# Fifteen raw buffers for the query weights, and another order of the loads behind them

**Profile.** The page is one execution under the profiler, slowest core; times in us unless marked ns, Lnnn a source line. Parts: engine busy times, 40 slices in busy tenths (PEclk is TensorE's granted clock), DMA queues, the critical chain, the costliest instruction groups (busy, mean ns, idle before and its releaser), DMA issues.

```text
span 674.3 us, 8995 instructions; the slowest of 8 cores (665.8 to 674.3 us)
## 1 busy us (share of the span) xinstructions
PE 641.5 (95%) x3341; PEld 543.5 (81%) x3341; DVE 538.0 (80%) x649; ACT 399.4 (59%) x586; POOL 69.9 (10%) x68
## 2 busy tenths in 40 slices
PE   4999999999999699999999999999999999999993
PEld 2877777888878466878998898898999999997882
DVE  3788988999996577897978886885477987797976
ACT  3444445444556553536654544587997788788862
POOL 0321222950001100000000000000000000022000
PEclk9999999999999899999999999999999999999998
DMA  7999998999859870665456663547979999947992
GB/s 222 324 328 333 330 302 285 293 335 329 252 182 295 287 254 27 220 203 158 162 180 219 168 203 99 179 134 252 321 262 293 332 321 334 316 160 257 317 342 82
DMA packets 41693, 166.74 MB, mean 247 GB/s; under 512 B 5025, under 2 KB 5297, under 8 KB 31025
## 3 DMA queue, kind: packets, MB, share of 16 engines
q1 hardware_dynamic: 41186, 164.85, 75.4%
q10 hardware_dynamic: 464, 1.32, 0.5%
HBM read 165.09 MB, written 1.06 MB: 246 GB/s over the span
## 4 chain that ended last, share of the span: by engine, by line
PE 42%; DMA 23%; DVE 21%; ACT 9%; issue 3%; SPq 1%; POOL 0%; DVEq 0%; POOLq 0%; ACTq 0%
PE psA L1502 12%; DMA ada<-ada_T 11%; PE psA L1565 5%; PE psB L1528 5%; DMA x_cols_raw<-x_cols 4%; PE psA L1422 4%; DVE ada L1149 4%; PE psB L1422 4%; PE psA L1440 3%; DMA wq_raw<-w_q 3%; ACT x_cols_raw L736 3%; PE psB L1484 3%; PE psB L1633 2%; DVE ada_gate L1225 2%; DMA wv_raw<-w_vo 2%
## 5 line engine op out<-in xcount | busy, mean ns | idle before, releaser
L1149 DVE SCALAR_TENSOR_TENSOR ada<-ada,c_row 128x2048 f32<-128x2048 f32 x32 | 73.3, 2292 | 14.0 <-DMA ada<-ada_T 7.1
L719 ACT ACTIVATE wg_hi<-wg_raw 128x512 fp32r<-128x512 f32 x64 | 39.5, 627 | 62.4 <-PE psB L1528 52.7
L1565 PE MATMUL psA<-attn_T_lo,x_cols_hi 128*128 128x512 f32 x192 | 66.3, 345 | 0.0
L1565 PE MATMUL psA<-attn_T_hi,x_cols_hi 128*128 128x512 f32 x192 | 65.7, 342 | 0.6 <-DVE attn_T_lo L992 0.3
L664 ACT ACTIVATE wkd_hi<-wkd_raw 128x512 fp32r<-128x512 f32 x32 | 20.2, 633 | 75.1 <-PE psB L1422 40.7
L1565 PE MATMUL psA<-attn_T_hi,x_cols_lo 128*128 128x512 f32 (+2 forms) x180 | 62.1, 345 | 0.0
L1502 PE MATMUL psA<-hT_hi,q_tilde_hi 128*128 128x384 f32 (+5 forms) x192 | 57.3, 353 | 2.5 <-DVE scores L1096 2.2
L1502 PE MATMUL psA<-hT_lo,q_tilde_hi 128*128 128x384 f32 (+5 forms) x192 | 55.1, 341 | 0.0
L1502 PE MATMUL psA<-hT_hi,q_tilde_lo 128*128 128x384 f32 (+5 forms) x192 | 55.0, 341 | 0.0
L992 DVE TENSOR_TENSOR wg_lo<-wg_raw,wg_hi 128x512 fp32r<-128x512 f32 x64 | 43.8, 687 | 11.5 <-ACT wg_hi L719 11.4
L1422 PE MATMUL psA<-hT_hi,wkd_hi 128*128 128x512 f32 x128 | 41.3, 404 | 9.4 <-DVE hT_lo L1008 9.2
(11 more groups left out here) (195 smaller groups left out, 1673.7 us busy)
## 6 DMA issues: line engine op xcount, KB each, us to landing
ada<-ada_T SPq DMA_DIRECT2D x32, 1024.0 KB, 16.3
wv_raw<-w_vo SPq DMA_DIRECT2D x32, 1024.0 KB, 9.5
wq_raw<-w_q SPq DMA_DIRECT2D x32, 512.0 KB, 8.2
wg_raw<-w_g SPq DMA_DIRECT2D x64, 256.0 KB, 3.4
ada_gate<-ada_T SPq DMA_DIRECT2D x16, 1024.0 KB, 8.5
xT<-x_T SPq DMA_DIRECT2D x16, 512.0 KB, 16.0
wkd_raw<-w_kd SPq DMA_DIRECT2D x32, 256.0 KB, 14.1
wk<-w_k SPq DMA_DIRECT2D x16, 512.0 KB, 6.8
```

The lines of the kernel that those rows point to most:

```text
L719: nc.scalar.activation(wg[e % WG_SPLITS][0][:], wg_raw[e % WG_SLOTS][:], ACT.Copy).then_inc(wg_hi_ready, 1)
L1149: nc.vector.scalar_tensor_tensor(out=ada[n % 4][:], in0=ada[n % 4][:], scalar=1.0, in1=c_row[:], op0=ALU.mult, op1=ALU.mult, accum_out=mod ...
L1565: last = nc.tensor.matmul(psA[:, to + P * jb0:to + P * (4 * half + 4)], xc_part(d, a)[:, kt, :], aT[b][:, attn_row(4 * half, kt), jb0 % 4: ...
```

**Old kernel.**

| what | value |
|---|---|
| device time, median of 3 runs | 672.66 us (671.79 to 672.76) |
| span of the profiled execution, slowest core | 674.3 us (665.8 to 674.3 over the cores) |
| TensorE matmul busy | 641.5 us, 95% |
| VectorE busy | 538.0 us, 80% |
| ScalarE busy | 399.4 us, 59% |
| DMA, mean over the span | 247 GB/s, 166.74 MB |
| issue to landing of a `w_q` block, median | 8.2 us |

**Computes.**

```python
mod = c_act @ ada_w[i] + ada_b[i]
shift, scale, gate = jnp.split(mod[:, None, :], 3, axis=-1)
h = rmsnorm(x, norm_g[i]) * (1.0 + scale) + shift
...
u = h @ w_in
q, k, v, gate = jnp.split(u, [2 * H * dk, 4 * H * dk, 4 * H * dk + DA_WIDTH], axis=-1)
...
s = jnp.einsum('bhmqd,bhmkd->bhmqk', qb, k).astype(jnp.float32)
```

**Change tried.** The raw query weights get fifteen buffers; six of them (at 20 to 44 KB) lie where the blocks `ada` lay during the dot products, four of these where `wk` 0 to 3 go later. A list says which buffer each block uses: fifteen once, then seven reused around the middle, then mostly 0 to 5. Blocks 9 to 14 wait for the last dot products alone. The loads of `wk` 0 to 3, of the bias and mask, of `ahead` and of the first three `wg` were issued ahead of block 9 and now stand between or behind the later blocks. On ScalarE and VectorE the splits of blocks 1 and 2 move ahead of some work on `hq` and of key copies.

```diff
-WQ_SLOTS = 9
-WQ_LATE = 4
-WQ_TURN = 2 * WQ_SLOTS
+WQ_SEMS = 4
+WQ_BEHIND_X = 9
+WQ_SLOT = (*range(15), 0, 1, 2, 7, 8, 6, 3, 4, 5, 0, 1, 2, 3, 4, 5, 11, 12)
...
-    wq_raw = [... enumerate((154, 150, 146, 142, 130, 126, 122, 118, 114))]
+    wq_raw = [... enumerate((154, 150, 146, 142, 130, 126, 122, 118, 114, 20, 24, 28, 32, 36, 40))]
...
             def load_wq(e):
-                if e < WQ_SLOTS:
+                if e < WQ_BEHIND_X:
                     sp.wait_ge(h_lo_ready, KT + (e + 1 if e < 4 else e + 3) + 1)
+                elif wq_before(e) is None:
+                    sp.wait_ge(mod_dotted, KSTEPS - 3 + (e - WQ_BEHIND_X) // 2)
                 else:
-                    sp.wait_ge(wq_lo_ready, wq_last(e) + 1)
+                    sp.wait_ge(wq_lo_ready, wq_before(e) + 1)
...
             def load_wk(n):
                 if n < WK_SLOTS:
-                    sp.wait_ge(mod_dotted, KSTEPS - 2)
+                    sp.wait_ge(wq_lo_ready, max(i for i in range(KSTEPS) if WQ_SLOT[i] == WQ_BEHIND_X + n) + 1)
...
-            load_wq(8)
-            for n in range(WK_SLOTS):
-                load_wk(n)
-            sp.wait_ge(mod_dotted, KSTEPS)
-            sp.wait_ge(hq_full_ready, KT)
-            sp.dma_start(bias[:], ...)
-            sp.dma_start(mask[:], ...)
-            sp.dma_start(ahead[:], ahead_in)
-            for e in range(3):
-                load_wg(e)
-            for e in range(WQ_SLOTS, KSTEPS):
+            for e in range(WQ_BEHIND_X - 1, KSTEPS):
                 load_wq(e)
-                if e == 13:
+                if e == 16:
+                    sp.wait_ge(mod_dotted, KSTEPS)
+                    sp.wait_ge(hq_full_ready, KT)
+                    sp.dma_start(bias[:], ...)
+                    sp.dma_start(mask[:], ...)
+                if e == 19:
                     load_xs(0)
+                if e == 22:
+                    sp.dma_start(ahead[:], ahead_in)
+                if e in (23, 25):
+                    load_wk((e - 23) // 2)
+                if e >= KSTEPS - 3:
+                    load_wg(e - KSTEPS + 3)
+            load_wk(2)
+            load_wk(3)
...
             split_wq_hi(0)
             take_keys(4)
+            split_wq_hi(1)
             make_hq_hi(KT - 2)
             make_hq_hi(KT - 1)
-            split_wq_hi(1)
+            split_wq_hi(2)
             take_keys(6)
             take_keys(7)
-            for e in range(2, KSTEPS):
+            for e in range(3, KSTEPS):
...
             split_wq_lo(0)
-            take_keys(5)
+            split_wq_lo(1)
             split_hq_lo(KT - 2)
             split_hq_lo(KT - 1)
-            split_wq_lo(1)
-            for e in range(2, KSTEPS):
+            split_wq_lo(2)
+            take_keys(5)
+            for e in range(3, KSTEPS):
```

More of the change, by code:

```diff
@@ L221, in build_program @@
     c_one = at("c_one", 110, [1, D])
-    wq_raw = [at(f"wq_raw{i}", kb, [P, HALF]) for i, kb in enumerate((154, 150, 146, 142, 130, 126, 122, 118, 114))]
+    wq_raw = [at(f"wq_raw{i}", kb, [P, HALF]) for i, kb in enumerate((154, 150, 146, 142, 130, 126, 122, 118, 114, 20, 24, 28, 32, 36, 40))]
     own_T = at("own_T", 52, [P, KT, P])
@@ L265, in build_program @@
     wkd_loaded = [sem(f"wkd_loaded{i}") for i in range(3)]
-    wq_loaded = [sem(f"wq_loaded{i}") for i in range(4)]
+    wq_loaded = [sem(f"wq_loaded{i}") for i in range(WQ_SEMS)]
     ahead_loaded = sem("ahead_loaded")
@@ L393, in wait_q_step, with wq_before @@
             engine.wait_ge(q_step, (KT - 1) * c + k + 1)
[L395 to L401, removed]
+    def wq_before(e):
+        return max((i for i in range(e) if WQ_SLOT[i] == WQ_SLOT[e]), default=None)
     def dots_of(d):
@@ L461, in load_wq @@
             def load_wq(e):
-                if e < WQ_SLOTS:
+                if e < WQ_BEHIND_X:
                     sp.wait_ge(h_lo_ready, KT + (e + 1 if e < 4 else e + 3) + 1)
-                else:
-                    sp.wait_ge(wq_lo_ready, wq_last(e) + 1)
-                if e >= 4:
-                    sp.wait_ge(wq_loaded[e % 4], 16 * (e // 4))
-                sp.dma_start(wq_raw[wq_slot(e)][:], w_q[e // KT, e % KT]).then_inc(wq_loaded[e % 4], 16)
+                elif wq_before(e) is None:
+                    sp.wait_ge(mod_dotted, KSTEPS - 3 + (e - WQ_BEHIND_X) // 2)
+                else:
+                    sp.wait_ge(wq_lo_ready, wq_before(e) + 1)
+                if e >= WQ_SEMS:
+                    sp.wait_ge(wq_loaded[e % WQ_SEMS], 16 * (e // WQ_SEMS))
+                sp.dma_start(wq_raw[WQ_SLOT[e]][:], w_q[e // KT, e % KT]).then_inc(wq_loaded[e % WQ_SEMS], 16)
             def load_xs(k):
@@ L571, in _ @@
                     load_wq(k - 8)
-            load_wq(8)
-            for n in range(WK_SLOTS):
-                load_wk(n)
-            sp.wait_ge(mod_dotted, KSTEPS)
-            sp.wait_ge(hq_full_ready, KT)
-            sp.dma_start(bias[:], alibi_in[:, 0:S]).then_inc(alibi_loaded, 16)
-            sp.dma_start(mask[:], alibi_in[:, S:S + P]).then_inc(alibi_loaded, 16)
-            sp.dma_start(ahead[:], ahead_in).then_inc(ahead_loaded, 16)
-            for e in range(3):
-                load_wg(e)
-            for e in range(WQ_SLOTS, KSTEPS):
-                load_wq(e)
-                if e == 13:
-                    load_xs(0)
+            for e in range(WQ_BEHIND_X - 1, KSTEPS):
+                load_wq(e)
+                if e == 16:
+                    sp.wait_ge(mod_dotted, KSTEPS)
+                    sp.wait_ge(hq_full_ready, KT)
+                    sp.dma_start(bias[:], alibi_in[:, 0:S]).then_inc(alibi_loaded, 16)
+                    sp.dma_start(mask[:], alibi_in[:, S:S + P]).then_inc(alibi_loaded, 16)
+                if e == 19:
+                    load_xs(0)
+                if e == 22:
+                    sp.dma_start(ahead[:], ahead_in).then_inc(ahead_loaded, 16)
+                if e in (23, 25):
[4 more added lines that the diff above has]
+            load_wk(3)
             load_xs(2)
@@ L672, in split_wq_hi @@
             def split_wq_hi(e):
-                act.wait_ge(wq_loaded[e % 4], 16 * (e // 4 + 1))
+                act.wait_ge(wq_loaded[e % WQ_SEMS], 16 * (e // WQ_SEMS + 1))
                 if e == 0:
@@ L679, in split_wq_hi @@
                     wait_q_step(act, e - 4)
-                nc.scalar.activation(wq[e % 4][0][:], wq_raw[wq_slot(e)][:], ACT.Copy).then_inc(wq_hi_ready, 1)
+                nc.scalar.activation(wq[e % 4][0][:], wq_raw[WQ_SLOT[e]][:], ACT.Copy).then_inc(wq_hi_ready, 1)
             def exp_map(m):
@@ L1020, in split_wq_lo @@
                 dve.wait_ge(wq_hi_ready, e + 1)
-                low(wq[e % 4][1][:], wq_raw[wq_slot(e)][:], wq[e % 4][0][:], wq_lo_ready)
+                low(wq[e % 4][1][:], wq_raw[WQ_SLOT[e]][:], wq[e % 4][0][:], wq_lo_ready)
             def take_q(c):
```

**Estimate beforehand.** TensorE should be the limit where the change acts: 18.97 us become 11.4 us (7.6 us back), plus 1.56 us and perhaps half of 0.76 us, 9.5 us, taken as 8.9 us: 663.8 us, range 660.5 to 668 us.

**Effect.** Change in run time: -0.5%.

The kernel after took 669.1 us (669.2 and 668.95), the kernel before 672.53 us (median of 4): a ratio of 0.995, 95% interval 0.9926 to 0.9974. Two more runs of the kernel after, with a lower clock on two cores of one die, are left out of both, and so are two such runs of a later kernel that is set beside these. The gain is about 3.4 us; 8.9 us were predicted. The profiled execution of after has a span of 667.4 us on its slowest core, core 3 (660.1 to 667.4 us over the cores; before 665.8 to 674.3 us).

The account below looks back on a forecast made before the run.

Parts of the forecast that it names:

- TensorE ran out of query weights: In the query steps TensorE idles 1.56 us before 221.57 and 3.25 us before 231.28; ScalarE waited 17.8 us for raw weights.
- ScalarE and VectorE (1.06 and 1.22 us a step) can follow 1.36 us: In the query steps, both engines' work per step fits within TensorE's undisturbed pace of 1.36 us a step.
- The sum: From 221.57 us to the first direct score, 18.97 us become 11.4 us; with idle time ahead, 9.5 us back.
- half of the 0.76 us ahead of the second query step stays: Before 200.04 us perhaps half of 0.76 us idle goes; key copies behind a third split lose the other half.
- reloads tied to earlier splits come in time: Query weight reloads are tied to splits five or more steps ahead of their use.
- the gain is kept behind the stretch: Behind the query steps TensorE hardly waits, so the gain is kept: 8.9 us taken.
- The other side, crowded key steps: Six early blocks crowd key-step transfers before 180 us and reloads come late: about 676 us; slower given 0.03.

**Why the prediction was wrong.**

The prediction was 663.8 us, 8.9 us below the kernel before; the kernel took 669.1 us. The main cause is the order of ScalarE's program: two copies that wait for late results stand ahead of splits of query weights that TensorE needs next, and cost it 2.8 us on every core.

- **That TensorE ran out of query weights, and that the change would end it: right.** Waits of ScalarE for raw query weights fell from 17.8 us to 1.3 us on the slowest cores, and from 15.1 to 19.4 us to at most 8.7 us on all. From first query step to first direct score the cores took 41.5 us on average before and 37.0 us after. The kernel before with blocks 9 to 31 loaded only by half needed 37.7 us, which shows that the shortage of data was nearly all of the loss that the change removed.
- **The step that failed: "ScalarE and VectorE (1.06 and 1.22 us a step) can follow 1.36 us".** The rates are right, and the order of the program was left out. In ScalarE's program the split of block 18 stands behind a copy of the first queries, which cannot start before query step 15 ends. From that end on the copy takes 1.57 us, the split 1.06 us and VectorE's part 1.24 us, 3.9 us and some issue time. TensorE has only two steps to do meanwhile, 2 x 1.36 = 2.7 us. That leaves a hole of 1.15 us on every core, and a copy of turned queries two steps later a second one of 1.06 us or more. In the kernel before the waits for data lay over the same place and hid them (on its slowest core ScalarE waited 2.18 us for block 18 behind the same copy). This is the main cause of the small gain: with these two copies one and two splits later (the second on VectorE too) in the program, and nothing else changed, the stretch fell from 37.0 to 32.8 us on average, and the kernel took 0.9864 of the time of the kernel before (0.9846 to 0.9882), 9.2 us less, where the change alone took 0.995. The two ratios are from two chips, each beside its own runs of the kernel before.
- **A second cost the prediction did not have: GpSimd.** Its multiplication of the bias (2.4 to 3.5 us, once) lands in this stretch, and a VectorE split beside it takes up to 3.4 us instead of 1.22 us. With only eight of the 1024 columns multiplied, all eight cores took 35.63 to 35.67 us, where the kernel after took 35.64 to 39.18 us: 1.4 us on average and 3.5 us on the worst core, where the clock fell behind a hole of 3.04 us. It costs this only because the splits had no lead; with ScalarE's copies moved one split took 3.35 us on one core and no matmul waited for it. The kernel before had such splits too (2.60 to 3.32 us on seven cores), so this was a cost left standing and not one that the change brought. Of the 4.2 us that were left to gain in the stretch, 2.8 us (35.65 to 32.83) are ScalarE's order by itself, 1.4 us the collision.
- **The sum, eight steps at 1.36 us and 0.5 us of transposes in place of 18.97 us, 9.5 us back in all: right as a bound.** With ScalarE's copies moved the same eight steps and transposes took 11.8 us (11.4 us in the sum; the transposes are eight, not four, and take 0.8 us). The sum was taken from the core with the longest span, with 42.8 us of this stretch; the mean core had 41.50 - 32.83 = 8.7 us to give, and needed the other order to give them. The 8.9 us forecast needed all of that, and the change alone gave 4.5 us of it.
- **That half of the 0.76 us ahead of the second query step stays: wrong by size, and small.** It went altogether, on all cores.
- **That reloads tied to earlier splits come in time: right.** Loading only half of each block from 15 on brought no core below 35.6 us. With ScalarE's copies moved, ScalarE waited 10.3 to 12.1 us for raw blocks, and TensorE stood idle on no core before the direct scores; behind their start it did once, 1.02 us on one core, so the loads have little to spare there.
- **That the gain is kept behind the stretch: right on average.** Direct scores 28.62 us in both, the rest 403.2 and 403.6 us. The time is that of the slowest core, though, and the collision falls differently on each: over the profiled executions the mean span fell by 5.6 us (669.3 to 663.7), 4.5 us of it in this stretch, and the measured time by 3.4 us. The stretch began 1.5 us earlier on average in the profiled execution of after; the kernel before with half loads, where no load ahead of block 9 is altered, began as early (194.0 us), so this is not laid to the change. How much of the missing 1.1 us between stretch and time is the uneven collision and how much is where the slowest core starts (197.65 us on core 3 of after, 194.4 us on average) was not measured and stays open.
- **The other side, crowded key steps: did not happen.** TensorE was busy for the full 10 us of each window from 180 to 220 us on the slowest core of the kernel after.

The Trainium skill bears on the second cost: SBUF — State Buffer, in its section on who interferes with whom, says that a VectorE instruction with two inputs in SBUF contends with a GpSimd instruction that reads SBUF, and that whoever issues first makes the other wait. The trace agrees: on core 4 of the kernel after the split that began at 225.27 us, 0.74 us into a GpSimd multiplication that ended at 226.90 us, took 2.72 us instead of 1.22 us, so nearly the 1.63 us that were left of the multiplication were added.

**What to carry to other kernels.**

When a shortage of data is removed, the next limit sits where the shortage was: look, on the engine that feeds the limiting one, for an instruction in the middle of its stream that waits for a late result, and count the steps between that result and the next thing fed. An average rate that fits does not tell of such a place. Put copies of late results behind as many independent splits as buffers allow; two such moves, made on top of the six more buffers and the new order of the loads, were worth nearly as much here as those (4.2 us of the same stretch against 4.5 us), the covered collision between VectorE and GpSimd among them. For a kernel on eight cores read the stretch on all of them: 1.15 us on every core is program order, 1.07 to 3.0 us from core to core is something that depends on timing.

**What the runs showed of the hardware.**

- VectorE and GpSimd: a 128x1024 float32 subtraction with both inputs in SBUF (1.22 us alone) took 2.72 us, 2.96 us and up to 3.43 us beside a GpSimd multiplication of the same size, whose own span was 2.34 to 3.47 us.
- At a lower granted clock the same program order costs less: the hole behind the query copy was 1.15 us at a granted clock of 1.00 and 0.72 us on the chip with 0.88 to 0.91 over the run (0.81 from 238 to 248 us on core 0). The two steps that cover the copy and the split lasted 1.58 us each there instead of 1.36 us, and ScalarE's and VectorE's instructions as long as at full clock (copy 1.57 us, split 1.06 us on ScalarE, median 1.22 us on VectorE): 1.57 + 1.06 + 1.22 - 2 x 1.58 = 0.69 us.
- TensorE's granted clock fell in the kernel before beside the long holes (0.66 from 230 to 235 us on core 2, behind a hole of 3.25 us), and stayed at 1.00 in all windows of the slowest core of the kernel after between 180 and 250 us, with holes of 1.67 us at most. On core 5 of the same execution, behind a hole of 3.04 us, the first pair of matmuls took 1.22 us instead of 0.61 us, the lower of the clock's two levels (1.2 GHz), for 2.7 us; the mean clock was 0.79 from 225 to 230 us. So the cost of a long hole is more than its length.
